# Hybrid backbone layer on eight cores: list-scheduler priorities taken from backward passes, query weights behind a later gate, opening PSUM banks laid differently

## The edit

`schedule` now runs the same forward pass as before, then twelve rounds: a backward pass walks the last order from its end, engine by engine, and gives every group the time from its start to the end (`tail`); a new forward pass takes the longest tail first, with a penalty of 10 us for a swap of the activation table. Of all thirteen orders the one with the shortest modelled end is kept. The loads of `wq0` wait for the seventh block of `modab` (index 6) in place of the second, and those of the halo chunk and of chunk 1 wait for `wq0`. In the opening, `psmod` turns over banks 4 to 6 in place of 3 to 6, the values of chunk 0 use banks 2 and 3 in place of 2 and 7, the norms banks 3 and 6, the spread matmuls of the pairs banks 4 and 6 in place of 3 and 5, and the first query pair banks 2 and 3.

```diff
+TABWAIT = 10
+PASSES = 12
+    def forward(self, preds, succ, pr, tabpen):
...
+                now = [g for g in ready[e] if late(g, e) <= free[e]]
+                if now:
+                    g = min(now, key=lambda x: pr[x] + (tabpen if swap(x, e) else 0))
+                    t = free[e]
...
+            if o.dma is not None:
+                wire = max(wire, t + c) + o.nbytes / 290000.0
+                done = near = wire + 2.0
+            end = max(end, t + c)
+            order.append(g)
...
+        return end, order, start, used, took
+
+    def backward(self, preds, succ, start, used, took):
+        ng = len(self.groups)
+        left = [len(x) for x in succ]
+        rt = [0.0] * ng
+        ready = {e: [] for e in self.ENG}
+        free = {e: 0.0 for e in self.ENG}
+        tail = [0.0] * ng
+        for g in range(ng):
+            if left[g] == 0:
+                ready[used[g]].append(g)
+        for _ in range(ng):
+            best = None
+            for e in self.ENG:
+                if not ready[e]:
+                    continue
+                now = [g for g in ready[e] if rt[g] <= free[e]]
+                if now:
+                    g = min(now, key=lambda x: -start[x])
+                    t = free[e]
+                else:
+                    g = min(ready[e], key=lambda x: (rt[x], -start[x]))
+                    t = rt[g]
+                if best is None or (t, -start[g]) < best[0]:
+                    best = ((t, -start[g]), e, g, t)
+            _k, e, g, t = best
+            ready[e].remove(g)
+            free[e] = t + took[g]
+            tail[g] = t + took[g]
+            for h in preds[g]:
+                o = self.groups[h][0]
+                if o.dma is not None:
+                    d = o.nbytes / 290000.0 + 2.0
+                elif used[h] == e:
+                    d = 0.0 if e == "pe" else 0.06
+                else:
+                    d = 0.22 if used[h] == "pe" else 0.1
+                rt[h] = max(rt[h], tail[g] + d)
+                left[h] -= 1
+                if left[h] == 0:
+                    ready[used[h]].append(h)
+        return tail
...
+        best = cur = self.forward(preds, succ, self.prio, TABPEN)
+        for _ in range(PASSES):
+            tail = self.backward(preds, succ, *cur[2:])
+            cur = self.forward(preds, succ, [-x for x in tail], TABWAIT)
+            if cur[0] < best[0]:
+                best = cur
...
-    psmod = [ps[3 + f % 4][:, 0:4].rearrange("p (w v) -> p w v", w=2) for f in range(8)]
+    psmod = [ps[4 + f % 3][:, 0:4].rearrange("p (w v) -> p w v", w=2) for f in range(8)]
...
-    n0 = chunk_norm(0, "a", 7)
-    nctx = Norm("c", CTX, 1, lambda k: hcT[:, k, :], lambda k: ("hcT", k), 7)
+    n0 = chunk_norm(0, "a", 3)
+    nctx = Norm("c", CTX, 1, lambda k: hcT[:, k, :], lambda k: ("hcT", k), 6)
...
-            vb = (2, 7)[t // 2]
+            vb = 2 + t // 2
...
-    load_x(4, "h")
-    load_x(1, "b")
-    dma("pool", flat(wq[0][:]), wqd[0], ("wq0",), "wq0", after=[("modab", 1)])
+    dma("pool", flat(wq[0][:]), wqd[0], ("wq0",), "wq0", after=[("modab", 6)])
+    load_x(4, "h", ("wq0",))
+    load_x(1, "b", ("wq0",))
...
-        s2, sk = spread(bones, "sq", ("psq%d" % i,), 3)
-        r2, rk = spread(permm, "vb", ("pvb%d" % i,), 5) if rp else (None, None)
+        s2, sk = spread(bones, "sq", ("psq%d" % i,), 4)
+        r2, rk = spread(permm, "vb", ("pvb%d" % i,), 6) if rp else (None, None)
...
-    v_unit(0, 1, 7)
+    v_unit(0, 1, 3)
...
-    q_pair(0, 0, 0)
+    q_pair(0, 0, 2)
```

More of the change, by code:

```diff
@@ L136, in final_wait, with swap, cost, late @@
         self.finals.append((eng, sems))
+    def forward(self, preds, succ, pr, tabpen):
+        ng = len(self.groups)
+        left = [len(p) for p in preds]
+        rt = [0.0] * ng
+        start, used, took = [0.0] * ng, [None] * ng, [0.0] * ng
+        ready = {e: [] for e in self.ENG}
+        free = {e: 0.0 for e in self.ENG}
+        wire = 0.0
+        table = None
+        order = []
+        engs = self.engs
+        def swap(g, e):
+            x = self.groups[g][0].tab
+            return e == "act" and x is not None and x != table
+        def cost(g, e, t):
+            o = self.groups[g][0]
+            c = 1.28 if swap(g, e) else 0.0
+            own = o.alts[e][1] if o.alts else self.sums[g]
+            if e == "dve" and o.sb and free["pool"] > t + 0.3:
+                own *= SHARE
+            return c + own
+        def late(g, e):
+            x = self.groups[g][0].alts
+            return rt[g] + (x[e][2] if x and len(x[e]) > 2 else 0.0)
+        for g in range(ng):
+            if left[g] == 0:
+                for e in engs[g]:
+                    ready[e].append(g)
+        end = 0.0
+        for _ in range(ng):
[8 more added lines that the diff above has]
+                else:
+                    g = min(ready[e], key=lambda x: (late(x, e), pr[x]))
+                    t = late(g, e)
+                c = cost(g, e, t)
+                key = (t, pr[g], c)
+                if best is None or key < best[0]:
+                    best = (key, e, g, t, c)
+            _k, e, g, t, c = best
+            for e2 in engs[g]:
+                ready[e2].remove(g)
+            free[e] = t + c
+            o = self.groups[g][0]
+            if e == "act" and o.tab is not None:
+                table = o.tab
+            start[g], used[g], took[g] = t, e, c
+            done = t + c + (0.22 if e == "pe" else 0.1)
+            near = t + c + (0.0 if e == "pe" else 0.06)
+            if o.dma is not None:
[3 more added lines that the diff above has]
+            order.append(g)
+            for h in succ[g]:
+                rt[h] = max(rt[h], near if engs[h] == (e,) else done)
+                left[h] -= 1
+                if left[h] == 0:
+                    for e2 in engs[h]:
+                        ready[e2].append(h)
+        return end, order, start, used, took
@@ L150, in schedule @@
                 succ[h].append(g)
[L151 to L186, removed]
-        glob = []
[L188 to L210, removed]
+        self.engs = [tuple(x[0].alts) if x[0].alts else (x[0].eng,) for x in self.groups]
@@ L211, in schedule @@
+        self.sums = [0.0 if x[0].alts else sum(o.cost for o in x) for x in self.groups]
+        best = cur = self.forward(preds, succ, self.prio, TABPEN)
[4 more added lines that the diff above has]
+                best = cur
+        glob = []
+        for g in best[1]:
+            ops, e = self.groups[g], best[3][g]
             if ops[0].alts:
@@ L212, in schedule @@
                 ops[0].eng, ops[0].fn = e, ops[0].alts[e][0]
[L213 to L218, removed]
             self.order[e].extend(ops)
             glob.extend(ops)
[L221 to L226, removed]
@@ L491, in mod_block @@
                                                         start=(k == 0), stop=(k == 7)),
-                     reads=[("m1b%d" % bi,), ("csil",)], writes=[PS(3 + fb % 4)], inc=(w == 1 and k == 7), cost=0.036)
+                     reads=[("m1b%d" % bi,), ("csil",)], writes=[PS(4 + fb % 3)], inc=(w == 1 and k == 7), cost=0.036)
     def mod_cols(fb):
@@ L496, in mod_cols @@
                                               in1=modb[:, fb:fb + 1].to_broadcast([128, 2]), op=ALU.add),
-             reads=[PS(3 + fb % 4), ("fcon",)], writes=[("modab", fb)])
+             reads=[PS(4 + fb % 3), ("fcon",)], writes=[("modab", fb)])
         T.op("dve", lambda e: e.scalar_tensor_tensor(out=modab[:, fb, 1, :], in0=psmod[fb][:, 1, :], scalar=1.0,
                                                      in1=modb[:, 8 + fb:9 + fb].to_broadcast([128, 2]), op0=ALU.add, op1=ALU.add),
-             reads=[PS(3 + fb % 4), ("fcon",)], writes=[("modab", fb)])
+             reads=[PS(4 + fb % 3), ("fcon",)], writes=[("modab", fb)])
         T.op("dve", lambda e: e.tensor_scalar(out=modab[:, fb, 1, :], in0=modab[:, fb, 1, :], scalar1=n1g[:, fb:fb + 1],
```

## The computation

```python
mod_x = silu(c) @ mod_w + mod_b                     # (B, 6D), shift/scale/gate of both sub-layers
mod_c = silu(c_ctx) @ mod_w + mod_b
sh1, sc1, g1, sh2, sc2, g2 = split(mod_x); csh1, csc1, ... = split(mod_c)
hc = rms_norm(ctx, norm1_g) * (1 + csc1) + csh1     # 256 context tokens
kc, vc = rms_norm(heads(hc @ w_k), k_norm_g), heads(hc @ w_v)
h = rms_norm(x, norm1_g) * (1 + sc1) + sh1
proj = h @ w_in                                     # q | k | v | pooling channels | gate logits
q = rope(rms_norm(heads(q), q_norm_g)); k = rope(rms_norm(heads(k), k_norm_g))
attn = window_attention(q, k, v, kc, vc, sink)      # +-128 tokens, and all context keys
a = attn @ w_attn_proj
p = multiscale_pool(pool_in, pool_w, pool_scale) @ w_pool_proj
x = x + g1 * ((sigmoid(ga) * a + sigmoid(gp) * p) @ w_out)
h2 = rms_norm(x, norm2_g) * (1 + sc2) + sh2
u, v = split(h2 @ w_up)
out = x + g2 * ((silu(u) * v) @ w_down)             # D = 1024, D_FF = 2816
```

## Baseline

| | before |
|---|---|
| median of 3 runs | 1074.23 us (1073.84 to 1075.21) |
| the profiled execution, time | 1073.95 us |
| its span on the slowest core | 1072.4 us (the eight cores: 1064.4 to 1072.4) |
| PE busy | 992.0 us, 93% |
| DVE, ACT, POOL busy | 499.8, 478.6, 205.9 us |
| chain that ended last | PE 83%, DMA 7%, DVE 4%, ACT 3% |

### Its profile

One profiled execution on the slowest core, in us unless ns is written; L12 is line 12 of the kernel. 1 busy time (PEld: TensorE's weight loads), 2 busy tenths in 40 slices (PEclk: granted clock), 3 DMA queues, 4 the chain that ended last, 5 costly groups with the idle time before them and its releaser, 6 DMA issues.

```text
span 1072.4 us, 15024 instructions; the slowest of 8 cores (1064.4 to 1072.4 us)
## 1 busy us (share of the span) xinstructions
PE 992.0 (93%) x6092; PEld 466.8 (44%) x6206; DVE 499.8 (47%) x927; ACT 478.6 (45%) x640; POOL 205.9 (19%) x235
## 2 busy tenths in 40 slices
PE   1476978899999999999999999999999999999998
PEld 0233544454444444445444444444444444444443
DVE  2368786666655565644237842214421225312244
ACT  3458777687887888765226761110011110011100
POOL 1021333555434445411120000000000000000000
PEclk9568989999999999999999999999999999999999
DMA  9984367553444545920772033221042220022034
GB/s 231 296 233 118 73 115 110 99 89 51 69 60 70 83 66 81 166 51 1 235 207 49 1 60 68 40 40 20 1 89 40 40 40 1 1 40 40 1 142 172
DMA packets 24502, 90.80 MB, mean 85 GB/s; under 512 B 2672, under 2 KB 3568, under 8 KB 20976
## 3 DMA queue, kind: packets, MB, share of 16 engines
q0 software_dynamic: 16416, 53.71, 30.5%
q1 hardware_dynamic: 8016, 36.11, 9.5%
HBM read 135.14 MB, written 8.39 MB: 134 GB/s over the span
## 4 chain that ended last, share of the span: by engine, by line
PE 83%; DMA 7%; DVE 4%; ACT 3%; issue 1%; POOL 1%; SPq 0%; DVEq 0%; ACTq 0%; POOLq 0%
PE psall L1254 28%; PE psall L980 17%; PE psall L1268 14%; PE psall L1183 5%; DMA m1f<-mod 4%; PE psall L595 4%; PE psall L788 4%; PE psall L818 3%; PE psall L875 3%; DMA m2w<-mod 1%; ACT pT L791 1%; DMA wpl<-w_pl 1%; POOL qT L374 1%; PE psall L832 1%; PE psall L724 1%
## 5 line engine op out<-in xcount | busy, mean ns | idle before, releaser
L1254 PE MATMUL psall<-h2T,wu 128*128 128x512 bf16 x1379 | 303.2, 379 | 1.5
L1254 PEld LDWEIGHTS psall<-h2T,wu 128*128 128x128 bf16 x1408 | 137.7, 98 | 166.2 <-DMA wu<-w_up_p 0.3
L1257 ACT ACTIVATE sil<-psall 128x512 f32<-128x512 f32 x88 | 52.4, 596 | 338.1 <-PE psall L1254 338.1
L1258 DVE TENSOR_TENSOR actT<-psall,sil 128x512 bf16<-128x512 f32 x88 | 60.8, 691 | 234.4 <-PE psall L1254 228.5
L791 ACT ACTIVATE pT<-psall 128x1024 bf16<-128x1024 f32 x160 | 159.5, 1023 | 19.7 <-PE psall L788 19.3
L1268 PE MATMUL psall<-actT,wd 128*128 128x512 bf16 x690 | 151.7, 379 | 0.7
L1271 DVE SCALAR_TENSOR_TENSOR xacc<-psall,dotc,xacc 128x512 f32<-128x512 f32 x96 | 72.1, 751 | 80.0 <-PE psall L1268 78.5
L1268 PEld LDWEIGHTS psall<-actT,wd 128*128 128x128 bf16 x704 | 68.9, 98 | 83.1
L980 PE MATMUL psall<-hall,rg 128*128 128x512 bf16 x303 | 72.3, 380 | 1.6 <-issue 1.0
L370 POOL DMA_DIRECT2D wu<-w_up_p x22 | 11.7, 534 | 281.9 <-PE psall L1254 281.3
L796 DVE TENSOR_TENSOR pT<-pT,cmt 128x1024 bf16<-128x1024 bf16 x64 | 52.3, 817 | 25.1 <-ACT pT L791 24.7
(11 more groups left out here) (185 smaller groups left out, 1262.6 us busy)
## 6 DMA issues: line engine op xcount, KB each, us to landing
rg<-w_c POOLq DMA_DIRECT2D x60, 256.0 KB, 4.2
wu<-w_up_p POOLq DMA_DIRECT2D x22, 512.0 KB, 5.0
m1f<-mod SPq DMA_DIRECT2D x8, 1024.0 KB, 29.7
m2w<-mod POOLq DMA_DIRECT2D x16, 512.0 KB, 6.4
xacc<-xT SPq DMA_DIRECT2D x4, 2048.0 KB, 10.1
out<-xacc SPq DMA_DIRECT2D x32, 256.0 KB, 2.1
cw<-w_c POOLq DMA_DIRECT2D x6, 768.0 KB, 18.1
xsta<-xT SPq DMA_DIRECT2D x2, 2048.0 KB, 14.8
```

Source lines behind the costliest of these rows:

```text
L1254: T.op("pe", lambda e, k=k, ab=ab: e.matmul(ps[bs + ab], lhsT=wu[us][:, ab, k, :], rhs=h2T[:, k, cc * 512:(cc + 1) * 512], start=(k == 0), ...
L1257: T.op("act", lambda e: e.activation(out=sil[si][:], in_=ps[bs], func=AF.Silu), reads=[PS(bs)], writes=[slk], tab="si")
L1258: T.op("dve", lambda e: e.tensor_tensor(out=actT[:, fi, cc * 512:(cc + 1) * 512], in0=ps[bs + 1], in1=sil[si][:], op=ALU.mult), reads=[PS( ...
```

## Expected

The prediction took transfers to bound the opening and TensorE to be nearly always busy from 300 us on. It took 5 us (opening) and 5 us (gaps) off 1074.23 us: about 1064 us, between 1053 and 1077 us.

## Measured

Run time went down by 1.4%.

The changed kernel takes 1060.49 us, median of 4 runs (1057.56 to 1061.03), beside 1074.68 us for the kernel before on the same chip; the ratio of their executions is 0.9863 with a 95% interval of 0.9844 to 0.9883, some 14.7 us (the medians are 14.2 us apart). 1064 us had been forecast, in a range of 1053 to 1077 us. The profiled execution's slowest core spans 1059.0 us, with PE busy for 986.7 us.

A forecast was written before the change was run, and what follows sets the result against it.

The forecast's parts named there:

- The gate: Opening: holding back the first half of the query weights brings the last modulation block about 6 us earlier, 5 us kept.
- The cost of the gate: Opening: query weights, halo chunk and chunk 1 land no earlier than before, so 5 of the 6 us count as kept.
- The passes: From 150 to 300 us: longest-tail order starts loads such as the second modulation weights earlier, recovering 5 of some 11 us of gaps.
- The other side: Opening and middle: order tuned to modelled times makes TensorE wait, chunk 1's norm is late; about 1080 us; slower: chance 0.19.
- The sum of 10 us: Whole kernel: 5 us kept in the opening plus 5 us of recovered TensorE gaps, taken off 1074.23 us.

## Looking back

### Why the prediction came out

**The main cause.** 1064 us had been forecast, between 1053 and 1077 us; the time fell to 1060.49 us, by 14.7 us (ratio 0.9863, interval 0.9844 to 0.9883). Two contributions of like size make this up, shown by building the parts apart. The hand-laid opening, gate and banks without the passes, gave 9.0 us; the passes with the old opening gave 7.1 us; together they are 16.1 us, the same as 14.7 us within the noise. All of it is won before the first gate matmul, at 209.7 us in place of 223.2 us, and nothing behind.

**The gate: right in mechanism and size.** The prediction held that the query weights take the wire from the modulation weights, that without them the last modulation block comes about 6 us earlier, and that 5 us of this are kept. The last modulation weights land 39.4 us after their issue in place of 45.9 us, the last modulation matmul starts 6.4 us earlier, and the gate alone gave 5.7 us (0.9928 to 0.9967). The halo chunk and chunk 1 were held back with the query weights; no run holds the query weights alone. The Trainium skill, "DMA: Bandwidth & Descriptors", section on queues, rings and completion order, says that a transfer engine takes turns between the queues that have work for it. By that, a load on GpSimd's queue slows those on the sync queue, and the landing times agree, 45.9 us with the query weights beside them and 39.4 us without, though they do not show the turns. The 12.5 us that the prediction read as the landing of the first half of the query weights is the median of both halves; the first half took 14.9 us. Nothing in its sum hangs on that.

**The cost of the gate: named, then sized at 1 us.** The held-back query weights do arrive late: with gate and banks but no passes TensorE waits 3.3 us for them. In the whole change GpSimd issues them 2.6 us earlier, at 44.16 us, and that wait is gone.

**The passes: size about right, place mostly wrong.** The prediction gave them 5 us, out of some 11 us of gaps of TensorE between 150 and 300 us. Its rows are of a core with missing matmul records; on the six cores that have theirs TensorE is busy for 45.1 and 98.2 us in the two stretches, and the gaps are 6.7 us. Alone the passes gave 7.1 us, and there the place is about right: the first scores stayed at 88.2 us, and the first gate matmul came 5.1 us earlier on the mean of the eight cores. Idle time from the one to the other fell by 1.8 us only (16.7 to 14.9 us, six cores); the rest is less busy time, part of it work that moved behind the first gate matmul (some 26 matmuls). In the whole change the passes are worth 5.7 us over gate and banks. On the mean of the eight cores they bring the first gate matmul 5.6 us forward (205.5 in place of 211.1 us), and 3.7 us of that are there already at the first scores (75.7 in place of 79.4 us). The wait for the second modulation weights, whose shortening was to be the gain, is 4.7 us beside 4.4 us. So the step that was off is that an order by longest tail gains by starting such loads earlier, in the gaps from 150 to 300 us: in the whole change two thirds of its gain lie in the opening, and that its 5 us agree with 5.7 us is in part luck.

**The banks: left out of the sum.** The prediction counted nothing for them. Before, both query pairs use the banks of the key pair, and ahead of the second pair TensorE stops for the readers of the first (2.94 us for its squares); with the new banks alone the second pair follows the first without a stop, the first scores come 3.7 us earlier and the time falls by 2.3 us (0.9967 to 0.9991). The other banks that were moved, of values, norms and spread matmuls, were not built apart. With passes and gate present, undoing the banks costs 5.8 us and undoing the gate 7.6 us, so in the whole change each is worth more than alone. One reason is in the trace: with the passes and the old banks the scheduler put the context's squares ahead of the last block of the first chunk on ScalarE, the context landed at 53.0 us, and the keys were done at 57.0 us, 1.8 us later than in the change, though their weights had landed as early. That is the smaller part of it. The stop behind the first query pair came back too, with 2.2 us. What else makes the interaction, and how much of it is the chance of a fresh order for every build, was not settled.

**The rivals.** The other side, that an order tuned to modelled times makes TensorE wait and chunk 1 comes too late, gave 1080 us (its terms, nothing kept and 8 us lost, make 1082) and did not come. The small constants arrive 26.5 us after issue, and the first modulation matmul waits 10.6 us, but this is no miss of the model: with 7.9 MB of float32, the constants and what stands ahead of them, on its one wire at 290 GB/s, and 2 us, the scheduler's formula puts that landing at about 29 us (an estimate), and it came at 30.3 us. With the constants moved to the front the first modulation matmul comes 3.6 us earlier and the time is the same to the fourth place (0.9863): the fourth modulation matmul comes 0.5 us earlier only, behind the cast of a block that lands at 32.6 us. Chunk 1 is issued 8.5 us later than before, and no engine waits for it.

The clock does not make the gain by itself: TensorE's granted clock from 50 to 75 us rose from 0.64 to 0.93 of full speed, but the banks alone also have 0.93 there and gain 2.3 us, and the passes alone have 0.64 and gain 7.1 us. It carries a share of it all the same. In the kernel before TensorE stood idle for 2.94 us behind the first query pair, the granted clock fell to 0.50 (1.2 GHz), and the first eight matmuls of the second pair took 3.59 us; in the changed kernel they run without the stop at 1.00 (2.4 GHz) and take 1.89 us. From the last key block to the first scores the eight cores went on average from 29.1 to 21.9 us, but their idle time only from 9.2 to 6.3 us; the granted clock there rose from 0.82 to 0.94, and the context's norm (1.9 us) had moved ahead.

The sum of 10 us was short of 14.7 us by the uncounted banks and by what gate and banks add to each other once the passes are there; the forecast time was 3.5 us too high.

### What to carry to other kernels

Read an opening bound by transfers as an order of needs: ask of every load beside the critical ones when its first reader could start, and hold it to just before that; the query weights, with two loads behind them, moved out of the way gave 5.7 us here. Look next at which buffers make a ready stage wait for the readers of the one before, since an earlier arrival is only kept if the next stage can follow. Before reading idle time from a trace, compare the counts of matmuls and of weight loads: here a core with 18 records missing showed 21.3 us of idle time in a stretch where the cores with all records showed 14.6 to 18.7 us. And build the parts of such a change apart, in all combinations where there are few: the parts gave 5.7, 2.3 and 7.1 us alone, but with the passes present the banks without the gate gave nothing more, and both gave 7.6 us.

### What was not expected of the hardware

In this kernel a small load behind large ones on the same queue waited for them almost in full: 93 KB of constants, issued at 3.78 us behind a chunk and three modulation blocks (5 MB), landed after 26.5 us, and after 2.8 us when issued first. A wait of 10.6 us in TensorE's list, the second longest up to 200 us, was worth nothing when it was halved: a wait in an opening counts only if what comes next was not waiting for something else as well.
